# Scores of a sparse attention for two items at a time on two halves of the rows, and expert ranks ahead of a weight split

### Which function is being tuned?

```python
# nsa_mixer: 16 heads of 64 columns, 4 groups, 256 tokens
p_slc = masked_softmax(einsum('bghqd,bgqkd->bghqk', qb, k_sel), smask)   # branch 0
o_slc = einsum('bghqk,bgqkd->bghqd', p_slc, v_sel)
p_win = masked_softmax(einsum('bghqd,bgkd->bghqk', qb, kw_b), wmask)     # branch 1
o_win = einsum('bghqk,bgkd->bghqd', p_win, vw_b)
o = gb[..., 0:1] * o_cmp + gb[..., 1:2] * o_slc + gb[..., 2:3] * o_win
# moe_ffn: 16 experts in 4 groups, per token the best group, in it the best two
s = sigmoid(xt @ w_router); biased = s + b_router
grp_score = top_k(biased.reshape(n, 4, 4), 2)[0].sum(-1); grp = argmax(grp_score)
_, top_e = top_k(where(in_grp, biased, NEG), 2); w = take(s, top_e); w = w / w.sum()
out = sum over experts of gate * (silu(x @ w_gate) * (x @ w_up)) @ w_down
```

### Which lines change?

**The loop** goes over pairs of items (t even). PE first waits for `p_ready` of item t-3, then does `nsa_scores(t)`: both masks, then for each tile the matmul of one side on rows 0 to 63 and of the other on rows 64 to 127, into two banks; each side signals `s_done` at its last. Then follow weigh(t-6), turn(t-3), the waits for the copy of t-4 and for `p_ready` of t-2, turn(t-2), and for every second pair the compressed blocks. DVE does the maxima of t and t+1, the shares of t-1, the copy of t-3, the shares of t. ACT does the exponentials of t, waits for the transposes of t-3, does those of t+1, and copies t-2. POOL is as before, one item after the other.

**In `moe`** DVE ranks first, and the `split_lo` that stood ahead stands behind `gates_ready`; `keep_warm` has 4 matmuls, not 8.

PE in the middle of the loop before: two items of one head pair and branch (L2261 mask, L2635 scores, L2644 transposes, L2663 values).

```diff
--- before.py
+++ after.py
@@ -1104,22 +1104,27 @@
...
-            for t in range(items + 5):
+            def nsa_exp(t):
+                act.wait_ge(nmax_ready, seen.more(nmax_ready))
+                act.activation(nsa_probs[:, t % 4, 0:P], psa[:, t % 4, 0:P], ACT.Exp,
+                               bias=nsa_top[:, t % 4, 0:1], accum_out=nsa_den[:, t % 4, 0:1])
+                act.activation(nsa_probs[:, t % 4, P:384], psa[:, t % 4, P:384], ACT.Exp,
+                               bias=nsa_top[:, t % 4, 1:2], accum_out=nsa_den[:, t % 4, 1:2]).then_inc(exp_done, 1)
+
+            for t in range(0, items + 6, 2):
+                if t < items:
+                    nsa_exp(t)
                 if 0 <= t - 3 < items:
-                    turn_of_t = seen.more(t_done)
-                    if (t - 3) % 2 == 0:
-                        act.wait_ge(t_done, turn_of_t)
-                        act.activation(nsa_probs_t[:, (t - 3) % 4], psd[:, 0, 0:384], ACT.Copy).then_inc(pt_ready, 1)
+                    act.wait_ge(t_done, seen.more(t_done))
                 if t < items:
...
+                    nsa_exp(t + 1)
...
+                if 0 <= t - 2 < items:
+                    act.wait_ge(t_done, seen.more(t_done))
+                    act.activation(nsa_probs_t[:, (t - 2) % 4], psd[:, 0, 0:384], ACT.Copy).then_inc(pt_ready, 1)
...
@@ -1639,7 +1644,6 @@
             mark(arena_free)
             units(4, projected_moments)
             token_norm(0, projected, turn_psd, 4)
-            split_lo()
...
 
-                moe_ring.extend(moe_raws(ring[0] % SLOTS)[3:])
                 dve.wait_ge(scores_ready, seen.more(scores_ready))
...
@@ -1732,6 +1735,8 @@
                 dve.scalar_tensor_tensor(r_tmp.rearrange(by_token, a=TT), r_sel.rearrange(by_token, a=TT), 1.0 / ALPHA,
                                          r_den.unsqueeze(2).broadcast_to([P, TT, NE]), ALU.mult,
                                          ALU.mult).then_inc(gates_ready, 1)
+                split_lo()
+                moe_ring.extend(moe_raws(ring[0] % SLOTS)[3:])
                 dve.wait_ge(gates_out, seen.more(gates_out))
...
@@ -1886,35 +1891,42 @@
...
-            for t in range(items + 6):
-                if t >= 9 and t % 4 == 1:
-                    i = (t - 9) // 4
+            def nsa_maximum(t):
+                dve.wait_ge(s_done, seen.more(s_done))
+                dve.tensor_reduce(nsa_top[:, t % 4, 0:1], psa[:, t % 4, 0:P], AX.X, ALU.max, negate=True)
+                dve.tensor_reduce(nsa_top[:, t % 4, 1:2], psa[:, t % 4, P:384], AX.X, ALU.max,
+                                  negate=True).then_inc(nmax_ready, 1)
+
+            def nsa_scale(t):
+                i, branch, side_of = t // 4, t % 4 // 2, t % 2
+                dve.wait_ge(exp_done, seen.more(exp_done))
+                gate = g_c[:, :, 2 * i + side_of, 1 + branch]
...
+
+            for t in range(0, items + 6, 2):
+                if t < items:
+                    nsa_maximum(t)
+                    nsa_maximum(t + 1)
+                if 0 <= t - 1 < items:
+                    nsa_scale(t - 1)
+                if 0 <= t - 3 < items:
+                    dve.wait_ge(t_done, seen.more(t_done))
+                    dve.tensor_copy(nsa_probs_t[:, (t - 3) % 4], psd[:, 1, 0:384]).then_inc(odd_pt_ready, 1)
+                if 0 <= t - 2 < items:
+                    seen.more(t_done)
+                if t < items:
+                    nsa_scale(t)
...
-                if t < items:
...
-                if 0 <= t - 1 < items:
...
-                if 0 <= t - 3 < items:
-                    turn_of_t = seen.more(t_done)
-                    if (t - 3) % 2 == 1:
-                        dve.wait_ge(t_done, turn_of_t)
-                        dve.tensor_copy(nsa_probs_t[:, (t - 3) % 4], psd[:, 1, 0:384]).then_inc(odd_pt_ready, 1)
             split_lo()
...
-            split_lo()
             moe(last=True)
...
@@ -2133,7 +2145,7 @@
...
-                keep_warm(8, psd_of(3))
+                keep_warm(4, psd_of(3))
...
-            def nsa_score(t):
...
-                i, branch, side_of = t // 4, t % 4 // 2, t % 2
-                out = psa[:, t % 4, 0:384]
-                diagonal(out, 1)
+            def nsa_scores(t):
...
+                i, branch = t // 4, t % 4 // 2
+                for u in (t, t + 1):
+                    diagonal(psa[:, u % 4, 0:384], 1)
                 for tt in range(TT):
                     keys = P * (tt + 1)
-                    ins = pe.matmul(out[:, P * tt:P * tt + keys], nsa_q[:, i, tt * P:tt * P + P],
-                                    (nsa_ks, nsa_kw)[branch][:, i // 4, side_of, 0:keys], start=False, stop=tt == 1,
-                                    skip_group_check=True)
-                ins.then_inc(s_done, 1)
+                    for side_of in range(2):
+                        r = slice(DH * side_of, DH * side_of + DH)
+                        ins = pe.matmul(psa[:, (t + side_of) % 4, P * tt:P * tt + keys],
+                                        nsa_q[r, i, tt * P:tt * P + P],
+                                        (nsa_ks, nsa_kw)[branch][r, i // 4, side_of, 0:keys], start=False,
+                                        stop=tt == 1, skip_group_check=True)
+                        if tt == 1:
+                            ins.then_inc(s_done, 1)
 
             def nsa_turn(t):
 
-                pe.wait_ge(p_ready, seen.more(p_ready))
                 for i in range(3):
                     ins = pe.transpose(psd[:, t % 2, P * i:P * i + P], nsa_probs[:, t % 4, P * i:P * i + P], ident)
                 ins.then_inc(t_done, 1)
 
+            def nsa_weigh_blocks(i):
...
+                if i == 0:
+                    pe.wait_ge(pt_copied, 1)
+                if i >= 2:
...
+                    pe.wait_ge(o_done, seen.more(o_done))
+                pe.matmul(psd[:, 2 + i % 2, 0:T], nsa_vc[:, i // 4, i % 2, :], nsa_pt[:, i // 2, :], start=True,
+                          stop=False, skip_group_check=True)
+
             def nsa_weigh(t):
 
                 i, branch = t // 4, t % 4 // 2
                 out = psd[:, 2 + i % 2, 0:T]
-                if branch == 0:
...
                 pe.wait_ge(odd_pt_ready, seen.more(odd_pt_ready))
...
@@ -2667,19 +2684,27 @@
...
-            for t in range(items + 4):
+            for t in range(0, items + 6, 2):
+                if 0 <= t - 3 < items:
...
+                    pe.wait_ge(p_ready, seen.more(p_ready))
                 if t < items:
-                    nsa_score(t)
-                if t >= 5 and t % 2 == 1:
...
-                    pe.wait_ge(pt_ready, seen.more(pt_ready))
+                    nsa_scores(t)
+                if 0 <= t - 6 < items:
+                    nsa_weigh(t - 6)
                 if 0 <= t - 3 < items:
                     nsa_turn(t - 3)
-                if t == items + 3:
+                if 0 <= t - 4 < items:
...
+                    pe.wait_ge(pt_ready, seen.more(pt_ready))
+                if 0 <= t - 2 < items:
+                    pe.wait_ge(p_ready, seen.more(p_ready))
+                    nsa_turn(t - 2)
+                if 0 <= t - 4 < items and t % 4 == 0:
+                    nsa_weigh_blocks((t - 4) // 4)
+                if t == items + 2:
                     for bank in range(3):
                         projected_residual(bank)
-                if t >= 5 and t % 2 == 1:
-                    nsa_weigh(t - 5)
             out_projection((KD - 2, KD - 1), o_done, late_residual=True)
             token_norm(turn_psd)
             moe()
```

More of the change, by code:

```diff
@@ L1888, in _ @@
             seen.more(t_done, DEPTH * NH)
-            for t in range(items + 6):
-                if t >= 9 and t % 4 == 1:
-                    i = (t - 9) // 4
+            def nsa_maximum(t):
[7 more added lines that the diff above has]
+                gate = g_c[:, :, 2 * i + side_of, 1 + branch]
+                step(dve.reciprocal(nsa_share[:, t % 4], nsa_den[:, t % 4]))
+                step(dve.tensor_tensor(nsa_share[:, t % 4], nsa_share[:, t % 4], gate, ALU.mult))
+                part = nsa_probs[:, t % 4, 0:P]
+                dve.tensor_scalar(part, part, nsa_share[:, t % 4, 0:1], None, ALU.mult).then_inc(share_ready, 1)
+            for t in range(0, items + 6, 2):
[11 more added lines that the diff above has]
+                    nsa_scale(t)
+                if t >= 8 and t % 4 == 0:
+                    i = (t - 8) // 4
                     dve.wait_ge(xh_ready, seen.more(xh_ready))
@@ L2650, in nsa_weigh @@
                 out = psd[:, 2 + i % 2, 0:T]
-                if branch == 0:
-                    if i == 0:
-                        pe.wait_ge(pt_copied, 1)
-                    if i >= 2:
-                        pe.wait_ge(o_done, seen.more(o_done))
-                    pe.matmul(out, nsa_vc[:, i // 4, i % 2, :], nsa_pt[:, i // 2, :], start=True, stop=False,
-                              skip_group_check=True)
```

### Where does the old version spend its time?

One profiled execution on the slowest core, in us unless ns is written; L12 is line 12 of the kernel. 1 busy time (PEld: TensorE's weight loads), 2 busy tenths in 40 slices (PEclk: granted clock), 3 DMA queues, 4 the chain that ended last, 5 costly groups with the idle time before them and its releaser, 6 DMA issues.

```text
span 1925.2 us, 30808 instructions
## 1 busy us (share of the span) xinstructions
PE 1904.2 (99%) x12038; PEld 1694.4 (88%) x12044; DVE 1452.8 (75%) x1939; ACT 1104.0 (57%) x1455; POOL 60.9 (3%) x61
## 2 busy tenths in 40 slices
PE   9999999999999999999999999999999999999998
PEld 7888999998889888999998888989788898688887
DVE  6876777777757776686678766785798878868997
ACT  6654545565546654554556555544677754656775
POOL 0000000000000000000000000000010001501000
PEclk9999999999999999999999999999999999999999
DMA  8655555355665656555365565542699854037994
GB/s 290 194 193 193 185 192 187 113 178 192 195 198 176 196 182 199 188 184 182 119 197 184 188 197 180 171 153 88 261 365 377 305 171 153 9 132 301 368 374 157
DMA packets 89682, 388.31 MB, mean 202 GB/s; under 512 B 10096, under 2 KB 10096, under 8 KB 74832
## 3 DMA queue, kind: packets, MB, share of 16 engines
q1 hardware_dynamic: 88992, 383.87, 58.6%
q0 software_dynamic: 560, 2.60, 0.3%
HBM read 385.38 MB, written 1.05 MB: 201 GB/s over the span
## 4 chain that ended last, share of the span: by engine, by line
PE 91%; DVE 5%; ACT 1%; DMA 1%; DVEq 1%; issue 1%; SPq 0%; POOL 0%; ACTq 0%
PE psa L1946 38%; PE psd L2052 9%; PE psa L2052 8%; PE psd L1946 7%; PE psd L2057 4%; PE psa L2104 4%; PE psd L2104 4%; PE psa L2057 4%; PE psa L2108 2%; PE psd L2108 2%; DVE w_lo L1161 1%; PE psa L2275 1%; PE psa L2635 1%; DMA raw<-weights 1%; PE psd L2663 1%
## 5 line engine op out<-in xcount | busy, mean ns | idle before, releaser
L1161 DVE TENSOR_TENSOR w_lo<-raw,w_hi 128x1024 fp32r<-128x1024 f32 x496 | 588.5, 1229 | 191.2 <-ACT w_hi L770 189.1
L770 ACT ACTIVATE w_hi<-raw 128x1024 fp32r<-128x1024 f32 x250 | 263.5, 1054 | 290.5 <-PE psa L1946 164.2
L1946 PE MATMUL psa<-x_both,w_hi 128*128 128x256 f32 x1984 | 360.7, 284 | 1.1 <-DVE arena L1574 0.6
L1946 PEld LDWEIGHTS psa<-x_both,w_hi 128*128 128x128 f32 x1984 | 309.6, 192 | 2.7 <-DVE arena L1574 0.8
L1946 PE MATMUL psa<-x_both,w_lo 128*128 128x256 f32 x992 | 280.6, 283 | 0.0
L772 ACT ACTIVATE w_hi<-raw 128x1024 fp32r<-128x1024 f32 x250 | 261.4, 1046 | 3.2 <-DMA raw<-weights 3.2
L1946 PE MATMUL psa<-w_hi,slots_x 128*128 128x512 f32 x640 | 201.8, 396 | 0.7 <-DVE w_lo L1156 0.5
L1946 PEld LDWEIGHTS psa<-x_both,w_lo 128*128 128x128 f32 x992 | 190.3, 192 | 0.0
L1156 DVE TENSOR_TENSOR w_lo<-raw,w_hi 128x2048 fp32r<-128x2048 f32 x60 | 139.0, 2316 | 12.2 <-ACT w_hi L765 11.3
L1946 PEld LDWEIGHTS psa<-w_hi,slots_x 128*128 128x128 f32 x640 | 116.5, 188 | 25.7 <-DVE w_lo L1156 2.5
L1946 PE MATMUL psa<-w_lo,slots_x 128*128 128x512 f32 x320 | 125.2, 391 | 0.0
(11 more groups left out here) (417 smaller groups left out, 3443.5 us busy)
## 6 DMA issues: line engine op xcount, KB each, us to landing
raw<-weights SPq DMA_DIRECT2D x500, 512.0 KB, 4.9
raw<-weights SPq DMA_DIRECT2D x60, 1024.0 KB, 6.8
raw_y<-weights SPq DMA_DIRECT2D x36, 1024.0 KB, 7.0
x<-weights SPq DMA_DIRECT2D x18, 1024.0 KB, 6.7
h<-x_in SPq DMA_DIRECT2D x1, 1024.0 KB, 5.0
result<-h SPq DMA_DIRECT2D x2, 512.0 KB, 2.9
sml<-smalls POOLq DMA_DIRECT2D x1, 831.0 KB, 10.5
cst<-consts POOLq DMA_DIRECT2D x1, 683.5 KB, 7.9
```

The source lines that it names most:

```text
L770: act.activation(w_hi[:, s, UNIT_HALVES[0]], raw[:, s, UNIT_HALVES[0]], ACT.Copy).then_inc(hi_done, 1)
L1161: dve.tensor_tensor(w_lo[:, s, c], raw[:, s, c], w_hi[:, s, c], ALU.subtract).then_inc(lo_done, 1)
L1946: ins = pe.matmul(out, lhs, rhs, start=first and n == 0, stop=last and n == 2, skip_group_check=True)
```

### How long did it take before?

| | us |
|---|---|
| median of 3 runs | 1929.99 (1929.3 to 1931.32) |
| the profiled execution, its own time | 1927.33 |
| its span, first to last instruction | 1925.2 |
| loop over the 32 items, in it | 1635.03 to 1694.93 |
| first `moe`, router to gather | from 1352.99 |
| second `moe`, router to gather | from 1723.53 |

### What was expected?

PE, busy 99% of the span, bounded the kernel before; the added wait would make the ring the loop's bound. +9.9 us in the loop and -2.05 in `moe` gave +7.85, from 1929.99 to 1937.8 us, range 1932.5 to 1943.

### Faster or slower?

Run time stayed within half a per cent, up by 0.37%.

The changed kernel takes 1937.19 us (median, 1934.84 to 1938.48) against 1929.42 for the kernel before in the same series: 1.0037 times as long, with a 95% interval of 1.0028 to 1.0047, so between 5.4 and 9.1 us slower. The forecast was 1937.8 us and +7.85 us; the medians differ by 7.8. The profiled execution of the changed kernel is the slowest of its series, 1938.48 us with a span of 1936.3, 11.1 longer than that of before. Three executions of the experiments, one in experiment 2 and two in experiment 4, took two to five times as long as the others and are left out of the medians and ratios.

The account below looks back on a forecast made before the run.

Parts of the forecast that it names:

- The ring: Loop: scores wait through DVE and POOL for the step before's scores; 4.14 us a pair against 3.52, +9.9 us.
- PE's own work: Loop: PE's work is at most 3.1 us a pair and fits inside the 4.14 us period.
- The saving by the halves: Scores on PE: row halves running together take 0.92 us a pair against 1.32, some 0.4 gained.
- Fill and drain "as before": Start and end of the loop: unchanged by the new order, 3.6 us.
- The clock was a rival: Loop: PE's idle time lets the clock fall to 1.2 GHz, up to +13 us, 1950 us; chance 0.04.
- `moe`, -2.05 forecast: Both `moe` stages: earlier ranks and four fewer warming matmuls save 2.05 us, ends -1.2 and -2.6.
- the forecast's value for no fall of the clock: Second `moe`: -1.5 us if the clock does not fall there, -0.85 if it does; -1.1 taken.
- The forecast of 0.95 for the first one: First `moe`: ranks ahead of the split start sooner, so PE goes on 0.95 us earlier.
- The moved split: `moe`: the 2.36 us split fits DVE's idle 3.13 us; later fetches stay hidden with 3 us to spare.
- That the halves do not run together: Scores on PE: row halves neither load nor run together, +11.3 us, 1941.2 us; chance 0.22.
- That PE stays the bound: Loop: PE's 3.1 us a pair sets the period, -8.8 us with `moe`, 1921.2 us; chance 0.10.
- Late fetches: Experts: unit 6 and the two behind it come 3 us late in both `moe`, +6 us, 1943.8; chance 0.05.

Follow-up runs that it names:

- experiment 2: The changed kernel with scores on all 128 rows again, without row halves, order and waits kept: 1937.65 us, ratio 1.0039 to the kernel before.
- experiment 4: The changed kernel with DVE doing the shares of item t-1 ahead of the maxima of t and t+1: 1927.30 us, ratio 0.9982 to the kernel before.
- experiment 3: The changed kernel with PE waiting ahead of the scores for exponentials, and for shares of t-3 only ahead of its transposes: 1921.84 us, ratio 0.9958 to the kernel before.
- experiment 5: The changed kernel with four added matmuls on zeros per pair at the end of PE's step: 1937.87 us, ratio 1.0041 to the kernel before.
- experiment 6: The changed kernel with twelve added matmuls on zeros per pair at the end of PE's step: 1940.25 us, ratio 1.0055 to the kernel before.
- experiment 8: The changed kernel with PE's wait for exponentials ahead of the scores and with scores on all 128 rows: 1925.57 us, ratio 0.9978 to the kernel before.
- experiment 7: The changed kernel run again unaltered, in a second series: 1938.27 us, ratio 1.0043 to the kernel before.
- experiment 1: The kernel before with only the `moe` part: ranks ahead of the weight split, four warming matmuls: 1928.34 us, ratio 0.9990 to the kernel before.
- experiment 9: The changed kernel with eight wide matmuls on zeros ahead of the first transposes and four behind, once: 1935.55 us, ratio 1.0032 to the kernel before.

### Why was the prediction right?

- **The ring, forecast 4.14 us a pair, measured 4.09.** Part by part: POOL's end to the masks 0.05 (forecast 0.09); masks' start to the first maximum 1662.44 - 1661.14 = 1.30 (0.23 + 0.19 + 0.86 = 1.28); four maxima and their gaps 1663.57 - 1662.44 = 1.13 (1.08); reciprocal to product 0.30 (0.38); product 0.30 (0.29); on to POOL 0.08 (0.09); POOL 0.93 (0.93). No part is off by more than 0.08. Four items take 1669.32 - 1661.14 = 8.18 us (8.2 to 8.3 forecast). PE is busy 54.94 of 71.00 us, 77% (near 80% forecast), and waits about 1 us a pair in 13 pairs of the loop (some 14 forecast). Experiments 3 and 4 break the ring at two places and the time falls both times; experiments 2, 5 and 6 change PE's work inside it, and the time stays until PE's work has filled the idle 1 us.
- **PE's own work, 3.1 us at most, measured 2.90**, with a period of 3.03 once the ring is open (experiment 3). The saving by the halves was put at 0.4 a pair. From first mask to first value it is 0.23 + 1.32 - 1.18 = 0.37 against the kernel before and 1.63 - 1.18 = 0.45 against the same order on all rows (experiment 2); in the period it is 0.33 (experiments 3 and 8), since a short wait for POOL takes part of it.
- **Fill and drain "as before" failed, by the clock alone.** This is the step of the sum that was wrong: turns in the fill ran at 1.2 GHz, +1.9 us in the profiled execution and +0.7 in experiment 7. Without the 1.9, fill and drain are 71.0 - 65.4 - 1.9 = 3.7 us, as before (3.6). The clock was a rival in the text, placed in the steady loop, where it did not fall in spite of PE's 27% idle; it fell behind the first turn, with PE busy 2.97 of 5.90 us. With this the loop is +11.1, where +9.9 was forecast; the ring alone, 16 x 0.57, is +9.1.
- **`moe`, -2.05 forecast.** By itself -2.2 us (-3.7 to -0.2, experiment 1), which agrees but cannot confirm a tenth. The second one gained 1.5, the forecast's value for no fall of the clock; the first lost 1.35 in the profiled execution, with a fall of 6.83 us where before had none, which another execution need not have: in experiment 1 it gained 0.30. The forecast of 0.95 for the first one did not take into account that the clock can move there by more than that.
- **The moved split was free.** DVE now waits 0.87 us behind it where it waited 3.13, and unit 6 was fetched at 1374.57, landed 4.7 us later at 1379.3 and was taken by ACT at 1382.43. I had put the fetch at 1372.1, 2.5 us too early, since the first `moe` ended later; the room was enough even so.
- **The rivals.** That the halves do not run together fell: of the eight scores of a pair, starts come in twos, 6 or 7 ns apart (1669.646 and 1669.653, 1669.859 and 1669.866, 1669.971 and 1669.978). That PE stays the bound is false for the changed kernel and nearly true for experiment 3 (its 1921.84 us is close to this rival's 1921.2); what separated the two was the place of one wait, as the prediction had it. Late fetches: no engine waited for a DMA in either `moe`.
- **The total.** The ring costs 0.8 less than forecast (9.1 for 9.9), the fall in the fill, which the sum lacks, nearly as much more (0.5 to 0.7, in one execution 1.9), and `moe` is as forecast within its interval. With the 0.7 the terms give 9.1 + 0.7 - 2.2 = 7.6. That the medians' +7.8 meets the forecast +7.85 so closely is luck; the mechanism and its size are not.

How much the clock in the fill costs in the average execution is open: the six profiles of kernels that keep the added wait (without the matmuls of experiment 9) had a fall there, five of 3.41 us and this one of 10.24; those without that wait had none. The short falls cost 0.5, 0.55 and 0.7 us in experiments 2, 5 and 7. The text of experiment 9 counts five and ties the fall to the changed order of PE; experiments 3 and 8 have that order without the wait, and no fall. The executions of the changed kernel do differ with the clock: at a mean granted clock of 0.998 they took 1934.84 to 1935.74 us, at 0.995 or 0.996 they took 1937.19 to 1938.48.

### What carries over to other kernels?

A change that makes an engine's work cheaper has to be read for the waits that it moves: follow each new wait back, and if the chain returns to the same instruction one step earlier, add up that ring before anything else, because the period is the longer of ring and work. A wait that protects a buffer should name the last reader of the buffer, here the exponentials, and not a later event that happens to imply it. And when an engine gets idle time, test the room with added work: where some of it costs nothing, saving more there gives nothing.

### What did the runs show of the hardware?

- Two float32 matmuls on two row halves, of 64 rows each, start 6 or 7 ns apart in all 64 pairs of records of the changed kernel, their weight loads too. Eight instructions take 0.86 us to the next one where the same order on all rows takes 1.41 (experiment 2). The halves start 0.32 us behind the first mask, all rows 0.22, so the gain is 0.45.
- The granted clock fell to 1.2 GHz (10.24 us in one execution, 3.41 in the others) behind the first turn of the loop, and not at all in the steady loop, where PE was busy 21.94 of 30.00 us in a period of 4.09. In the one profile with twelve wide matmuls on zeros around the first transposes (experiment 9) it stayed at 2.4 GHz.
- In the router's stage the fall moves between executions of like kernels: at 1726.8 for 3.41 us in the kernel before, at 1355.8 for 6.83 in the changed one, in both stages in experiment 1. A difference of 1 us in that stage is read from many runs, not from one profile.
